# Recurrence's output projection merged into the feed-forward program, and three opening programs into one

## The edit

`opening` is one block in place of `setup`, `first_norm` and `lora_weights`: x goes to buffers of its own behind the constants in the same queue; column sums of the squares are taken with the squares as the stationary operand (a result of 128 by 1), the root is taken by GpSimd as a power on 128 by 4 numbers, and a matmul with the identity spreads it; GpSimd's low-rank loads and products run in the same block. In `rwkv` w_o is loaded at slot 27 of 32 and z of groups 0 to 2 at step 31 of 35. `rwkv_out` is gone; `ffn(0)` begins with the same 256 matmuls (`project`), and norm, residual and the feed-forward's own pre-norm of group g are placed among the matmuls of the next groups; scaling and residual of group 3 are placed among the first up-projections.

```diff
 OFF_Z = 98432
 OFF_W = 131200
+OFF_WO = 65536 + 16384
...
 
-def setup(k):
+def opening(k):
+
     d = k.d
-    d_cst, v_set = k.sem("d_cst"), k.sem("v_set")
+    A = lambda n, dt: k.walloc(n, dt)
+    k.wreset(OFF_X)
+    la = A(8 * 288, BF16).rearrange("p (k f) -> p k f", k=8)
+    lb = A(8 * 288, BF16).rearrange("p (k f) -> p k f", k=8)
+    wd2a2 = A(1024, BF16)
+    g2w = A(2 * 1024, BF16).rearrange("p (c f) -> p c f", c=2)
+    k.wreset(32768)
+    wide = A(NCST, F32)
+    raw = A(8 * 288, BF16).rearrange("p (k f) -> p k f", k=8)
+    hg = [k.bf(OFF_H + i * 8208, 8 * 513).rearrange("p (c t) -> p c t", c=8) for i in range(4)]
+    k.wreset(OFF_Z)
+    xg = [A(8 * 512, F32).rearrange("p (c t) -> p c t", c=8) for _ in range(4)]
+    sq = [A(8 * 512, BF16).rearrange("p (c t) -> p c t", c=8) for _ in range(2)]
+    e4 = A(16, F32)
+    rs = A(16, F32)
+    d_cst, v_set, d_hs, d_lw, g_lw = (k.sem(n) for n in ("d_cst", "v_set", "d_hs", "d_lw", "g_lw"))
+    a_sq, p_ss, v_rs, g_rt, p_sb, v_h, g_h0 = (k.sem(n) for n in ("a_sq", "p_ss", "v_rs", "g_rt", "p_sb", "f_h", "g_h0"))
+    d_x = [k.sem("d_x%d" % i) for i in range(4)]
 
     def sp(e, w):
-        e.dma_start(out=k.f32(OFF_Z, NCST), in_=d["cst"][:, :]).then_inc(d_cst, 16)
+        e.dma_start(out=wide, in_=d["cst"][:, :]).then_inc(d_cst, 16)
         e.dma_start(out=k.par[:, 0:NPAR], in_=d["par"][:, :]).then_inc(d_cst, 16)
+        for tg in range(4):
+            e.dma_start(out=xg[tg], in_=d["x"][tg, :, :, :]).then_inc(d_x[tg], 16)
+        for tg in range(1, 4):
+            w.wait_ge(v_h, 9 * tg + 8)
+            e.dma_start(out=d["hs"][tg, :, :, :], in_=hg[tg]).then_inc(d_hs, 16)
+        w.wait_ge(d_hs, 48)
+
+    def act(e, w):
+        for tg in range(4):
+            w.wait_ge(d_x[tg], 16)
+            w.wait_ge(p_ss, tg - 1)
+            for c in range(8):
+                e.activation(sq[tg % 2][:, c, :], xg[tg][:, c, :], AF.Square).then_inc(a_sq, 1)
+
+    def pe(e, w):
+        def spread(tg):
+            w.wait_ge(g_rt, tg + 1)
+            for tb in range(4):
+                ins = e.matmul(k.bank(4 + tg, tb * 128, (tb + 1) * 128), rs[:, 4 * tg + tb:4 * tg + tb + 1].to_broadcast([128, 128]), k.ident,
+                               start=True, stop=True)
+            ins.then_inc(p_sb, 1)
+
+        w.wait_ge(v_set, 1)
+        for tg in range(4):
+            w.wait_ge(a_sq, 8 * (tg + 1))
+            for tb in range(4):
+                for c in range(8):
+                    ins = e.matmul(k.bank(tg, tb, tb + 1), sq[tg % 2][:, c, tb * 128:(tb + 1) * 128], k.onesb[:, 0:1], start=c == 0, stop=c == 7)
+            ins.then_inc(p_ss, 1)
+            if tg > 0:
+                spread(tg - 1)
+        spread(3)
 
     def dve(e, w):
+        def mean(tg):
+            w.wait_ge(p_ss, tg + 1)
+            e.tensor_scalar(e4[:, 4 * tg:4 * tg + 4], k.bank(tg, 0, 4), 1.0 / D, 1e-6, ALU.mult, ALU.add).then_inc(v_rs, 1)
+
         w.wait_ge(d_cst, 32)
-        wide = k.f32(OFF_Z, NCST)
         e.tensor_copy(k.cstb[:, 0:768], wide[:, 0:768])
         e.tensor_copy(k.cstb[:, 768:832], wide[:, 1280:1344])
         e.tensor_copy(k.cst[:, 0:128], wide[:, 0:128])
         e.tensor_scalar(k.par[:, NPAR + 72:NPAR + 80], k.par[:, 144:152], 0.5, None, ALU.mult)
         e.tensor_scalar(k.par[:, NPAR + 80:NPAR + 88], k.par[:, 152:160], 8.0, None, ALU.mult).then_inc(v_set, 1)
         w.wait_ge(v_set, 1)
-
-    k.run(sp=sp, dve=dve)
-
...
+        mean(0)
         for tg in range(4):
...
+            if tg < 3:
+                mean(tg + 1)
+            w.wait_ge(p_sb, tg + 1)
             for c in range(8):
...
+                e.scalar_tensor_tensor(hg[tg][:, c, 1:513], xg[tg][:, c, :], k.pcol(0, c), k.bank(4 + tg), ALU.mult, ALU.mult).then_inc(v_h, 1)
             w.wait_ge(v_h, 9 * tg + 8)
             if tg < 3:
                 e.tensor_copy(hg[tg + 1][:, :, 0:1], hg[tg][:, :, 512:513]).then_inc(v_h, 1)
         w.wait_ge(v_h, 35)
 
...
     def pool(e, w):
+        def root(tg):
+            w.wait_ge(v_rs, tg + 1)
+            e.tensor_tensor(rs[:, 4 * tg:4 * tg + 4], e4[:, 4 * tg:4 * tg + 4], k.mhalf.to_broadcast([128, 4]), ALU.pow).then_inc(g_rt, 1)
+
         e.dma_start(out=raw[:, :, 0:64], in_=rows(d["w_decay1"][:, :])).then_inc(d_lw, 16)
         e.dma_start(out=raw[:, :, 64:128], in_=rows(d["a1"][:, :])).then_inc(d_lw, 16)
         e.dma_start(out=raw[:, :, 128:288], in_=rows(d["g1"][:, :])).then_inc(d_lw, 16)
...
         e.dma_start(out=wd2a2[64:128, :], in_=d["a2"][:, :]).then_inc(d_lw, 16)
         e.dma_start(out=g2w[:, 0, :], in_=d["g2"][0:128, :]).then_inc(d_lw, 16)
         e.dma_start(out=g2w[0:32, 1, :], in_=d["g2"][128:160, :]).then_inc(d_lw, 16)
+        e.memset(hg[0][:, :, 0:1], 0.0).then_inc(g_h0, 1)
+        w.wait_ge(v_set, 1)
+        root(0)
+        root(1)
         w.wait_ge(d_lw, 16 * 7)
...
+        for n, (lo, hi, i) in enumerate(((0, 64, 1), (64, 128, 4), (128, 288, 5))):
             mu_bc = k.par[:, 64 + i * 8: 72 + i * 8].unsqueeze(2).to_broadcast([128, 8, hi - lo])
             om_bc = k.par[:, NPAR + i * 8: NPAR + i * 8 + 8].unsqueeze(2).to_broadcast([128, 8, hi - lo])
             e.tensor_tensor(la[:, :, lo:hi], raw[:, :, lo:hi], om_bc, ALU.mult)
+            if n < 2:
+                root(2 + n)
             ins = e.tensor_tensor(lb[:, :, lo:hi], raw[:, :, lo:hi], mu_bc, ALU.mult)
         ins.then_inc(g_lw, 1)
         w.wait_ge(g_lw, 1)
...
+        w.wait_ge(g_h0, 1)
+
+    k.run(pe=pe, act=act, dve=dve, pool=pool, sp=sp)
 
 
 def lay(view, off, *dims):
...
     d_hb, d_z = k.sem("d_hb"), [k.sem("d_z0"), k.sem("d_z1")]
+    d_wo, d_zl = k.sem("d_wo"), [k.sem("d_zl%d" % i) for i in range(4)]
+    wo = k.bf(OFF_WO, 8 * 1024).rearrange("p (k f) -> p k f", k=8)
+    zl = [k.bf(OFF_WO + 16384 + i * 8192, 8 * 512).rearrange("p (c t) -> p c t", c=8) for i in range(3)]
...
 
+        def out_weights():
+            w.wait_ge(p_k, 24)
+            w.wait_ge(p_r, 24)
+            w.wait_ge(p_v, 24)
+            e.dma_start(out=wo, in_=d["w_o_rwkv"][:, :, :]).then_inc(d_wo, 16)
+
         def one(u):
             w.wait_ge(v_ab, u + 1)
             e.tensor_tensor(T_(0), X_(0), id64b, ALU.add).then_inc(g_T0, 1)
...
             if unit(u + 3): weights(u + 3)
+            if u == 27: out_weights()
             if unit(u + 1): product_kt(u + 1)
             if unit(u + 2): rates(u + 2)
             if step(u - 1): variance(u - 1)
...
                 e.dma_start(out=hb, in_=d["hs"][tg + 1, :, :, :]).then_inc(d_hb, 16)
+            if m == 31:
+                w.wait_ge(p_k, NU)
+                w.wait_ge(p_r, NU)
+                w.wait_ge(p_v, NU)
+                w.wait_ge(d_z[0], stored(30))
+                w.wait_ge(d_z[1], stored(29))
+                for tg in range(3):
+                    e.dma_start(out=zl[tg], in_=d["zs"][tg, :, :, :]).then_inc(d_zl[tg], 16)
             w.wait_ge(g_z, m + 1)
             for i, x, n in runs(m, 8):
                 zo = lay(d["zs"][x // 8, :, x % 8, :], (m - x) * 128, (384, n), (1, 128))
...
     d_y = k.sem("d_y")
+    if l == 0:
+        wo = k.bf(OFF_WO, 8 * 1024).rearrange("p (k f) -> p k f", k=8)
+        zT = [k.bf(OFF_WO + 16384 + i * 8192, 8 * 512).rearrange("p (c t) -> p c t", c=8) for i in range(3)]
+        zT.append(k.bf(OFF_D, 8 * 512).rearrange("p (c t) -> p c t", c=8))
+        d_wo, d_x, d_zl = k.sem("d_wo"), [k.sem("d_x%d" % i) for i in range(4)], [k.sem("d_zl%d" % i) for i in range(4)]
+        p_fo, v_fo, a_fs = k.sem("p_fo"), k.sem("v_fo"), k.sem("a_fs")
     base = lambda hf: (2 * l + hf) * 44
     down = lambda hf, oc: (2 * l + hf) * 8 + oc
     PRE, POST = (0, 1), (2, 3)
-    norm = lambda stage, g: 8 * l + 2 * stage + g
+    FRONT = 4
+    LATER = [(1, 0), (1, 1), (2, 0), (2, 1), (3, 0), (3, 1)]
+    ORDER = [[(4, 0), (4, 1), (0, 0), (4, 2), (0, 1), (4, 3)] + LATER, [(0, 0), (0, 1)] + LATER][l]
+    norm = lambda stage, g: 12 * l + ORDER.index((stage, g))
+    added = lambda hf: 32 + 16 * (2 * l + hf)
 
     def pe(e, w):
...
                 w.wait_ge(v_cv, base(hf))
+                if l == 0:
+                    w.wait_ge(v_fo, 32)
             else:
                 w.wait_ge(v_cv, N - 2)
             for g in range(2):
...
                 w.wait_ge(a_ns, 8 * (4 * l + 2 * stage + g + 1))
+            elif stage == FRONT:
+                w.wait_ge(a_fs, 8 * (g + 1))
             else:
                 w.wait_ge(a_os, 16 * (2 * l + stage - 2) + 15 + g)
+            src = h[:, :, gs[g]] if stage == 0 else sq[g % 2]
             w.wait_ge(v_ne, Q)
             for tb in range(4):
                 for c in range(8):
-                    ins = e.matmul(k.bank(6, tb, tb + 1), sq[g][:, c, tb * 128:(tb + 1) * 128], k.onesb[:, 0:1], start=c == 0, stop=c == 7)
+                    ins = e.matmul(k.bank(6, tb, tb + 1), src[:, c, tb * 128:(tb + 1) * 128], k.onesb[:, 0:1], start=c == 0, stop=c == 7)
...
             for tb in range(4):
```

(155 more changed lines are left out.)

42 lines of the change are left out of this document (1 added, 41 removed).

## The program it belongs to

```python
def rms_norm(x, g):
    xf = x.astype(jnp.float32)
    y = xf * lax.rsqrt(jnp.mean(xf * xf, axis=-1, keepdims=True) + RMS_EPS)
    return (y * g.astype(jnp.float32)).astype(x.dtype)
...
    for l in range(DEPTH):
        h = rms_norm(x, norm_g[l, 0])
        if l < N_A_LAYERS:
            h = rwkv7_time_mix(h, ...)      # ends with (y * g) @ w_o
        else:
            h = swa_sink_attention(h, ...)
        x = x + rms_norm(h, norm_g[l, 1])
        h = conv_ffn(rms_norm(x, norm_g[l, 2]), w_up[l], conv_w[l], conv_b[l], w_down[l])
        x = x + rms_norm(h, norm_g[l, 3])
```

## Baseline

| | |
|---|---|
| median of 3 runs | 2687.25 us (2685.32 to 2688.21) |
| profiled execution: its time, its span | 2690.13 us, 2688.2 us |
| span and granted clock of the eight cores | 2653.5 to 2688.2 us, 0.885 to 0.903 |
| busy share: PE, DVE, ACT, POOL | 81%, 56%, 43%, 40% |
| granted clock and DMA, 0 to 50 us | 0.89, 208 GB/s |
| granted clock, 134 to 1000 us | 0.92 |
| granted clock, 1035 to 1105, 1105 to 1140, 1140 to 1175, 1175 to 1210 us | 0.80, 0.73, 0.50, 0.94 |
| in `ffn`: one spread of a root over 128 partitions (L1206, fp32, 8 matmul instructions), at the half clock | 2.05 us |
| starts of two up-projections behind each other, as ACT takes them (L1264) | 1181.19 and 1184.59 us |
| their work on DVE (L1288, L1290, L1292) | 1.28, 1.28 and 0.15 us |

### Profiler output for the unedited kernel

The page is one execution under the profiler, slowest core; times in us unless marked ns, Lnnn a source line. Parts: engine busy times, 40 slices in busy tenths (PEclk is TensorE's granted clock), DMA queues, the critical chain, the costliest instruction groups (busy, mean ns, idle before and its releaser), DMA issues. The chain is left out here.

```text
span 2688.2 us, 67417 instructions; the slowest of 8 cores (2653.5 to 2688.2 us)
## 1 busy us (share of the span) xinstructions
PE 2164.0 (81%) x26752; PEld 1194.0 (44%) x26752; DVE 1494.5 (56%) x2187; ACT 1163.9 (43%) x1912; POOL 1079.3 (40%) x1053
## 2 busy tenths in 40 slices
PE   2278988888888846459999996688998669999995
PEld 0045655556555632134444443344554334444442
DVE  5356656666654514757727842366655447727842
ACT  3046555566565521134514420266656334514420
POOL 0236666667566531435415623200201234415623
PEclk7689988999998957779999997789897679999997
DMA  5222131221221116034443531611110034444733
GB/s 184 43 53 42 31 60 31 43 56 35 44 44 32 21 31 198 0 55 72 73 84 56 90 62 30 91 24 23 33 17 1 1 55 76 74 79 87 122 63 90
DMA packets 84532, 155.00 MB, mean 58 GB/s; under 512 B 33760, under 2 KB 35040, under 8 KB 82688
## 3 DMA queue, kind: packets, MB, share of 16 engines
q0 software_dynamic: 52480, 109.86, 25.0%
q1 hardware_dynamic: 31744, 40.84, 4.6%
HBM read 244.77 MB, written 15.73 MB: 97 GB/s over the span
## 5 line engine op out<-in xcount | busy, mean ns | idle before, releaser
L1172 PE MATMUL pp<-arena 128*128 128x512 bf16 x2816 | 612.5, 380 | 11.7 <-DVE arena L1320 11.3
L1172 PEld LDWEIGHTS pp<-arena 128*128 128x128 bf16 x2816 | 275.6, 98 | 345.0 <-issue 17.5
L1264 ACT ACTIVATE arena<-pp,par_sb 128x1024 f32<-128x1024 f32 x176 | 211.9, 1204 | 332.5 <-PE pp L1172 332.3
L1374 POOL TENSOR_TENSOR arena<-arena 128x1024 bf16<-128x1024 f32 x88 | 207.4, 2356 | 320.1 <-DVE arena L1292 201.0
L1185 PE MATMUL pp<-arena 128*128 128x512 bf16 x1408 | 309.2, 382 | 0.0
L1288 DVE SCALAR_TENSOR_TENSOR arena<-pp,par_sb,arena 128x1023 f32<-128x1023 f32 x176 | 225.5, 1281 | 106.0 <-ACT arena L1264 105.8
L752 ACT ACTIVATE arena<-pp 128x1536 bf16<-128x1536 f32 (+1 forms) x160 | 204.8, 1280 | 76.1 <-PE pp L576 62.9
L1290 DVE SCALAR_TENSOR_TENSOR arena<-pp,par_sb,arena 128x1022 f32<-128x1022 f32 x176 | 225.5, 1281 | 19.1 <-DVE arena L1288 0.9
L442 PE MATMUL pp<-arena 128*128 128x512 bf16 x768 | 203.2, 410 | 31.8 <-DVE arena L814 20.9
L1185 PEld LDWEIGHTS pp<-arena 128*128 128x128 bf16 x1408 | 138.6, 99 | 167.5 <-issue 4.9
L1326 DVE COPY arena<-pp 128x512 f32<-128x512 f32 x64 | 43.9, 690 | 225.7 <-PE pp L1185 225.7
(11 more groups left out here) (222 smaller groups left out, 4512.8 us busy)
## 6 DMA issues: line engine op xcount, KB each, us to landing
arena<-w_up POOLq DMA_DIRECT2D x176, 256.0 KB, 4.6
arena<-w_rkv POOLq DMA_DIRECT2D x32, 768.0 KB, 7.2
arena<-w_down POOLq DMA_DIRECT2D x32, 704.0 KB, 6.6
arena<-x SPq DMA_DIRECT2D x8, 2048.0 KB, 21.0
arena<-w_q POOLq DMA_DIRECT2D x32, 256.0 KB, 4.5
y<-arena SPq DMA_DIRECT2D x32, 256.0 KB, 2.4
arena<-zs SPq DMA_DIRECT2D x4, 1024.0 KB, 21.7
hs<-arena SPq DMA_DIRECT2D x3, 1026.0 KB, 4.7
```

What stands on the lines that cost most here:

```text
L1172: ins = e.matmul(k.bank((n % 3) * 2 + g), wup[N % NW][:, kk, :], h[:, kk, gs[g]], start=kk == 0, stop=kk == 7)
L1264: e.activation(cv[n % 4], pair(n), AF.Identity, bias=cb(ch), scale=cw(2, ch)).then_inc(a_cv, 1)
L1374: e.tensor_tensor(G[:, i, :], cv[(2 * i) % 4], cv[(2 * i + 1) % 4], ALU.mult).then_inc(g_G, 1)
```

## On the chip

New time over old: 0.9631, so faster.

| | before | after |
|---|---|---|
| median | 2687.73 us (2685.32 to 2691.82, 4 runs) | 2590.92 us (2584.92 to 2781.8, 4 runs) |
| ratio | | 0.9631, 95% interval 0.9596 to 0.9666 |
| profiled execution: span of the slowest core | 2688.2 us | 2583.0 us |

The change makes the kernel 3.7% faster: 99 us by the ratio.

What follows compares the result with a forecast made beforehand. In both stretches engines mostly wait for each other; afterwards loads pace the opening and TensorE's work most of the merged projection. Savings of 24 + 87 less 5 us given back make 106 us: 2581 us, range 2556 to 2608.

Steps and rivals of the forecast that it cites:

- TensorE waits 12.3 us in each group and then the chain of a group runs under the next projection: Output projection: TensorE's 12.3 us wait for VectorE in each group goes, one group's chain running under the next projection.
- the forecast of 87 us saved: Recurrence's end to first up-projection: up-projections begin near 1088 us less the earlier shift, not at 1175.9, saving 87 us.
- 75 us of work for TensorE and 11 us of waits and last products: Merged front: four times about 15 us plus at most 15 us of work, some 5 us waits, 6 us last products.
- the column sums and spreads: Merged front, TensorE: five column sums of 1 us and five fp32 spreads of 2.05 us, at most 15 us.
- TensorE waits 25 us for its weights: Before the output projection: TensorE's 25 us weight wait ends, as weights and three z groups are already there.
- given back: Fourth group's scaling and residual on the first up-projections, with store delays in the recurrence's tail: 5 us lost.
- The opening: Start to recurrence: earlier loads, low-rank work alongside, no reciprocals; recurrence begins near 68 us, not 92.0, saving 24 us.
- the 208 GB/s: Opening's loads: 11 MB at 208 GB/s or somewhat more pace it and end at 45 to 50 us.
- 7 us for the last store: End of the opening: the last store takes about 7 us, after about 14 us of norm work and products.
- The way to a slower kernel: Half clock held through merged projection and most of first feed-forward half: 55 and 90 us more, 2726 us; slower 0.03.

## Looking back

### Why the prediction was right, and where it missed

The prediction was 106 us faster (2581 us, range 2556 to 2608); the kernel became 99 us faster (ratio 0.9631, 0.9596 to 0.9666), at 2591 us. The main cause is that TensorE waits far less around the output projection of the recurrence: on the slowest core 25 us for its weights became 5.4, and of the stage behind them it was idle 17 of 86 us where it had been idle 77 of 155. On the mean of eight cores, from the recurrence's last result to the first up-projection of the feed-forward, the kernel before took 176.5 us and the changed one 90.5. That is 86 us of the 94 that the mean core gained; 4.5 us went back inside the recurrence, 3.5 behind the projection, and the new opening gave 15.7.

**The step "TensorE waits 12.3 us in each group and then the chain of a group runs under the next projection" was right in its sum, incomplete in its cause.** From first projection to first up-projection the stage fell from 154.9 to 86.7 us. That the forecast of 87 us saved met the 86 is in part luck: it had 75 us of work for TensorE and 11 us of waits and last products, and measured on the slowest core were 68.9 us busy and 17 idle. The work was too large since the column sums and spreads were put at up to 15 us; with a spread at 1.05 to 1.13 us and not 2.05 they took some 10.

Two things changed there at once, the order of the work and the length of a group's norm, and the prediction gave the gain to the order. With the old norm kept and only its order changed, the stage took 133.7 us: 21 us less. With the new norm kept in serial order it took 114.5 us: 40 us less. Both give 68. The long chain of the kernel before, third group (GpSimd's pass follows the reciprocal, VectorE's residual follows GpSimd at its pace, and TensorE's next group waits for the first eviction behind it):

```profile
1101.44 3.35 DVE L246 RECIPROCAL arena<-arena 128x512 f32<-128x512 f32 x1 [2.19 <-ACT arena L261]
...
1105.00 12.51 POOL L268 TENSOR_TENSOR arena<-arena 128x512 f32<-128x512 f32 x8 [18.14 <-DVE arena L246]
1106.37 12.35 DVE L250 SCALAR_TENSOR_TENSOR arena<-arena,par_sb 128x512 f32<-128x512 f32 x8 [1.57 <-POOL arena L268]
...
1119.79 9.35 PE L232 MATMUL pp<-arena 128*128 128x512 bf16 x32 [12.30 <-DVE arena L244]
```

The short norm (a root on 128 by 4 numbers and a matmul that spreads it, in place of a reciprocal of 3.35 us, a GpSimd pass of 12.5 us and a VectorE pass that follows it at GpSimd's pace) pays most, since it leaves only some 6 us a group to hide; the order hides most of those and of the pre-norms behind the fourth group, and keeps TensorE's clock up.

The split between the two is not quite clean. Of the 40 us, 33 lie between the first matmuls of the first and the fourth group (98.5 us before, 65.9 with the short norm in serial order); 7 lie behind them, where the end of a block between residual and pre-norm is gone too. And the two kernels with the short norm project into six banks of PSUM, the two with the long one into four; no run changed that alone. In the kernel with only the order changed, the four evictions ahead of a reciprocal took some 6.6 us, where four whose results wait take 2.5 us before the change: by these numbers an estimate of up to 4 us a group is owed to the banks and not to the norm.

The windows over the stage on the slowest core, before, with only the order changed, and after (stretch, length, busy us of PE, PEld, DVE, ACT and POOL, clock, DMA share, GB/s):

```profile
1021.00:1176.00 155.00, 78.46 (x369) 35.16 (x370) 95.02 (x86) 33.37 (x54) 56.38 (x42) 0.72 0.28 85
```

```profile
1013.00:1149.00 136.00, 78.45 (x368) 35.39 (x368) 88.72 (x86) 33.48 (x54) 56.46 (x42) 0.74 0.32 97
```

```profile
982.00:1068.00 86.00, 68.86 (x448) 34.65 (x456) 47.93 (x77) 29.17 (x49) 38.49 (x36) 0.92 0.46 132
```

Only the order changed: TensorE is idle 58 of 136 us, and the passes of VectorE (busy 89 us) and GpSimd (56) that wait for each other set the pace. Both changed: VectorE is busy 48 us, TensorE idle 17 of 86.

**TensorE's clock was left out of the sum.** Its granted clock over the stage rose from 0.72 of full speed (the levels are 1.2 and 2.4 GHz) to 0.92, and TensorE was busy 68.9 us instead of 78.5. Before, the clock was lower in a group's wait for VectorE and also in the projection behind it; after, it was 1.00 from 988 to 1036 us, through most of the first three groups. Windows of the kernel before (a projection, the wait behind it) and of the one after (the first 15 us of projecting), same columns:

```profile
1058.00:1075.00 17.00, 16.26 (x65) 6.76 (x66) 8.35 (x9) 5.63 (x9) 0.64 (x1) 0.85 0.00 1
1075.00:1089.00 14.00, 1.85 (x9) 0.65 (x7) 13.03 (x10) 0.00 (x0) 11.86 (x8) 0.68 0.00 0
```

```profile
985.00:1000.00 15.00, 14.95 (x69) 6.76 (x69) 6.07 (x9) 6.21 (x9) 0.78 (x2) 1.00 1.01 230
```

With the new norm in serial order the clock was 0.78 over the stage and TensorE was busy 79.1 us, 10 of the 28 us that the serial order cost. The Trainium skill, "TensorE: Matmul & The Clock Gate", section "HAM oscillation — how this bites in real kernels", says that waits inside a matmul loop put the array back to its slow clock and the work after them starts slow; the trace agrees, with 0.68 in the wait and 0.85 in the work around it.

**The early loads: "TensorE waits 25 us for its weights" was right as a wait, too large as a gain.** The wait of 25.05 us became 5.43. With the loads put back to the start of the feed-forward program it was 27.75 us, but the recurrence without them took 890.8 us where two kernels of that chip with them took 896.6 and 896.9 (one profiled execution each). Net they save about 14 us. The prediction's 5 us "given back" named stores in the recurrence's tail and the fourth group's residual; measured were 4.5 in the recurrence and 3.5 behind the projection, the latter within what cores differ by.

**The opening was the term that was mis-sized: 24 us forecast, 15.7 measured.** The step had the loads end at 45 to 50 us, 14 us of norm behind them, so VectorE's end at about 61, then 7 us for the last store. On the mean of the cores VectorE ended at 62.7 us, close to that, but by another way and so by luck. The last input piece was squared from 35.6 us already: the 208 GB/s that it was priced at was an average over 50 us with gaps, and from 10 to 30 us the input came at 309 and 327 GB/s. GpSimd's order, in which two roots wait behind the low-rank loads until 50.3 us (TensorE idle 11.4 us), used that up. What failed is the last store: 11.7 us from VectorE's end to the recurrence's start at 74.4, not 7.

The order of the roots, which the prediction had overlooked, turned out to cost under 1 us: with all roots ahead of the low-rank wait, VectorE ended at 55.3 us on the mean of the cores and the recurrence started at 70.2, against VectorE's end at 60.7 and 61.0 and starts at 70.7 and 71.0 in two kernels of that chip with the roots late. With two of the three stores left out as well the recurrence started at 57.5 us. So the start is held by the stores of the normed groups to DRAM. The DMA issues before, after, and with the roots early (size, median us from issue to landing):

```profile
hs<-arena SPq DMA_DIRECT2D x3, 1026.0 KB, 4.7
```

```profile
hs<-arena SPq DMA_DIRECT2D x3, 1026.0 KB, 8.4
```

```profile
hs<-arena SPq DMA_DIRECT2D x3, 1026.0 KB, 13.6
```

With the roots early the stores stand closer and land later, 13.6 us and not 8.4, so whatever VectorE gains is lost in the landing. Closeness within a core is not all of it, as the one store that was left took 8.6 us, against 4.7 in the kernel before. The likeliest reason is that all eight cores now store in the same microseconds (before, four cores ended their last products at 59.8 to 60.5 us and the other four at 63.6 to 64.3; with the roots early all eight at 54.9 to 55.8), but no run isolated it.

With the old opening put back beside the merged front the mean core ended 15.7 us later, so the opening's part stands by itself.

**The way to a slower kernel, the half clock held through the projection and the first feed-forward half,** did not come about: the clock in the stage was 0.92, and the part behind it took 3.5 us more than before on the mean of the cores, not 90.

### What to carry to other kernels

When a stage is both shortened and overlapped, price the two apart: here overlap alone gave 21 us, the shorter chain alone 40 (part of it perhaps owed to two more PSUM banks), and together 68. A wait that another engine's long pass sets was hidden only in part by order, 21 of 37 us, while that pass stood between the evictions that free the banks. And a stage that ends with stores which the block waits for can be paced by their landing: here 5 to 6 us less compute ahead of them brought the start forward by less than 1 us.
